# Splitting the next stage's first operands within the stage before it, at both ends of the output stage

## The chip, the cores and the metric

One core of one Trainium2 chip runs the whole program. The metric is the device time of one execution in microseconds (us), the median of several. The profile speaks of the engines as PE (TensorE), DVE (VectorE), ACT (ScalarE), POOL (GpSimd) and SP (SyncE, which here only issues DMAs).

## The reference

One transformer layer over 1024 prompt tokens and 32 sample tokens, D = 1024, float32:

```python
h = rmsnorm(x, norm1_g) * (1 + sc1) + sh1          # sh1 .. gt2 from silu(c) @ W_ada + b_ada
o = concat(retention(h @ W_in ...), hgrn2(h @ W_in ...))   # 4 + 4 heads, D_MIX = 1024
x = x + gt1 * (o @ W_out)
h = rmsnorm(x, norm2_g) * (1 + sc2) + sh2
y = sum over the 2 chosen of 16 experts: w_e * ((silu(h @ W_gate[e]) * (h @ W_up[e])) @ W_down[e])
out = rmsnorm(x + gt2 * y, final_norm_g)
```

The outputs are the normalised tokens and the mixers' new states.

## The kernel before

**Precision.** A matmul that has to be exact to float32 is made of three in the faster format `F32R`: both operands are split into a high part (ScalarE copies it, rounding) and a low part (VectorE subtracts: raw less high), and PE adds hi*hi, hi*lo and lo*hi. So each weight chunk of 128 x 1024 costs one ScalarE copy and one VectorE subtraction before PE can use it.

**Stages.** Five `Block`s follow one another, and at the end of each all engines meet: condition, mixers, output, experts, combine. No instruction of a stage starts before the last one of the stage before it, with its awaited DMAs, is done.

*Mixers* (`phase_mixers`): a loop of 4 rounds (heads), each over 9 token tiles (the sample tile first, then the 8 prompt tiles), written as a pipeline: in step i the engines work at tiles i, i-1, i-2 and so on. The gated output of a tile (`o_out`) is stored to `o_scr` in HBM, through ScalarE's queue, and the last one through SP's (`late_stores`). After the loop SP loads the first six chunks of W_out into `raw`; the engines' other work ends with the last tile.

*Output* (`phase_output`): for each of the 9 tiles in `ORDER`, PE multiplies the tile's `o` (from `o_scr`, split into `o_hi` and `o_lo`) by W_out (8 chunks `w_hi[k]`, `w_lo[:, k]`): 48 matmuls of 512 columns a tile, tile 0 chunk by chunk as the splits come, the others by halves of the output. VectorE multiplies by the gate, adds x, and normalises to `h2`; SP stores that to `h_scr`. In the second half of tile i, after its second chunk, PE turns `h2` of tile i-1 (`to_logits`) and later scores it. VectorE picks the experts per group of tiles (`choose`, `enter`), and GpSimd writes each token's number into the experts' lists with indirect DMAs (L1453, two per tile). Before tile 0's `h2` there is

```python
def norm_rows(q, rows):
    dve.wait_ge(rows_in, 48)
```

which counts three DMAs: the rows of `mod[0]`, the gain, and `mod[1]`, which lies in `raw[:, 3:6]` and is loaded only when all eight chunks are split (`lo_done`, L1407). SP's order there: o tiles 0 and 1, W_out chunks 6 and 7 (each behind a split that frees its buffer), x and modulation rows, o tile 2, gain, x tile 1, `mod[1]`, the router's weights. In tiles 4 and 5 SP also loads the first six chunks of expert 0 into `raw`, and after the last W_out matmul the other six into `more`, whose place held W_out's high parts. At its end the stage waits for these and for GpSimd's scatters.

*Experts* (`phase_experts`): 16 experts, each with 12 chunks of weights in 6 pairs (`slot_pairs`). SP loads the lists, GpSimd copies a column of them to `index` (L1883) and gathers the expert's 128 rows of `h_scr` (L1887); PE turns them, ScalarE and VectorE split them; PE runs 48 matmuls for gate and up and 24 for down. Tokens beyond 128 go in *rest* tiles of 32, which PE multiplies straight from the raw chunks (`rest_gate`, `rest_down`). SP loads pair p of the next expert as soon as pair p of this one is split (`lo_done`) and no rest tile needs it any more (`rest_pe`). Expert 0's six pairs are split at the start of the stage: ScalarE splits three, waits for x, then splits three more; VectorE two, x, one, and three more.

## Time and profile before

| | us |
|---|---|
| median of 3 runs (1151.81 to 1155.33) | 1153.13 |
| the profiled execution | 1147.19 |
| its span, first to last instruction | 1145.4 |
| mixers end, output stage begins, at | 558.76 |
| output stage ends, expert stage begins, at | 714.90 |

Busy shares of the span: PE 90%, VectorE 64%, ScalarE 52%, GpSimd 21%; mean granted TensorE clock 0.963 of full. Times in the profile count from the start of its span. A number in brackets behind a timeline row is the engine's idle time before it, with what ended that.

### The profile page before, as it was taken

Reading aid. Unit: us, or ns where it says so; the run is one execution under the profiler, and the core shown is the slowest. Engines: PE = TensorE matmul, PEld = TensorE weight load, DVE = VectorE, ACT = ScalarE, POOL = GpSimd, SP = SyncE. Lnnn points to the kernel's source line nnn. Section 1 sums busy time; section 2 is a strip of 40 time slices with the busy share of each in tenths; the row PEclk is TensorE's granted clock in tenths of the full one; section 3 lists DMA queues with packets and bytes.
Section 4 is the critical chain, followed back from the end, with each engine's and each line's share of the span. In section 5 each row is a group of like instructions: output and inputs, shape, how many; then the busy total and the mean of one; then the engine's idle time right before and its main releaser. Section 6 shows DMA issues by size and latency. Waiting matters only on the chain. (4 is left out here: it accounts for less than half of the span.)

```text
span 1145.4 us, 25894 instructions
## 1 busy us (share of the span) xinstructions
PE 1030.2 (90%) x8560; PEld 849.6 (74%) x8561; DVE 734.3 (64%) x1315; ACT 591.1 (52%) x1154; POOL 245.7 (21%) x517
## 2 busy tenths in 40 slices
PE   4699999999999999999499994699899999999926
PEld 3598889978997889888377784478677776777712
DVE  3635783377635773577656666778876675777448
ACT  5644555455534554455622211767766665667343
POOL 0004530165104530453000113100210010101060
PEclk9999999999999999999799995799999999999978
DMA  8822342053215312242553443889999997999374
GB/s 306 267 78 80 86 116 75 27 133 93 66 38 151 96 39 70 79 122 94 160 168 95 148 135 129 270 296 369 369 338 319 321 321 260 333 320 356 124 291 190
DMA packets 202253, 209.88 MB, mean 183 GB/s; under 512 B 15596, under 2 KB 169060, under 8 KB 201892
## 3 DMA queue, kind: packets, MB, share of 16 engines
q1 hardware_dynamic: 184128, 177.17, 48.8%
q0 software_dynamic: 5712, 18.23, 4.5%
q10 hardware_dynamic: 12340, 13.44, 3.4%
q8 instruction: 55, 0.90, 0.3%
q14 instruction: 18, 0.15, 0.0%
HBM read 184.72 MB, written 24.08 MB: 182 GB/s over the span
## 5 line engine op out<-in xcount | busy, mean ns | idle before, releaser
L755 POOL TENSOR_TENSOR mixers_span<-early_two_rows 128x128 f32<-128x128 f32 (+1 forms) x244 | 116.7, 511 | 0.0
L2058 DVE TENSOR_TENSOR experts_w_lo<-all_raw,experts_w_hi 128x2048 fp32r<-128x2048 f32 x48 | 109.5, 2284 | 6.4 <-ACT experts_w_hi L1939 6.4
L2058 DVE TENSOR_TENSOR experts_w_lo<-all_raw_more,experts_w_hi 128x2048 fp32r<-128x2048 f32 x48 | 108.3, 2286 | 7.0 <-ACT experts_w_hi L1939 7.0
L978 PE MATMUL early_ps_proj<-early_w_hi,early_h_hi 128*128 128x512 f32 x256 | 106.7, 417 | 0.0
L2226 PE MATMUL experts_ps_g<-experts_w_hi,experts_x_hi 128*128 128x512 f32 x256 | 104.4, 408 | 2.2 <-DVE experts_x_lo L2064 2.2
L2227 PE MATMUL experts_ps_g<-experts_w_lo,experts_x_hi 128*128 128x512 f32 x256 | 100.5, 392 | 1.7 <-issue 1.7
L980 PE MATMUL early_ps_proj<-early_w_hi,early_h_lo 128*128 128x512 f32 x256 | 101.0, 395 | 0.0
L979 PE MATMUL early_ps_proj<-early_w_lo,early_h_hi 128*128 128x512 f32 x256 | 100.8, 394 | 0.0
L2228 PE MATMUL experts_ps_g<-experts_w_hi,experts_x_lo 128*128 128x512 f32 x256 | 100.6, 393 | 0.0
L1939 ACT ACTIVATE experts_w_hi<-all_raw 128x2048 fp32r<-128x2048 f32 x48 | 91.5, 1911 | 12.8 <-DMA all_raw<-in_W_up_e_dram 8.9
L1939 ACT ACTIVATE experts_w_hi<-all_raw_more 128x2048 fp32r<-128x2048 f32 x48 | 91.6, 1913 | 4.1 <-DMA all_raw_more<-in_W_up_e_dram 3.5
L1883 POOL COPY experts_index<-experts_lists 128x1 int32 (+2 forms) x25 | 21.2, 846 | 280.2 <-PE experts_ps_x L2127 191.3
L956 PE MATMUL early_ps_proj<-early_h_hi,early_w_hi 128*128 128x352 f32 x240 | 78.2, 326 | 3.0 <-POOLq L722 2.2
L1112 DVE TENSOR_TENSOR early_w_lo<-all_raw,early_w_hi 128x1024 fp32r<-128x1024 f32 x30 | 35.6, 1221 | 69.7 <-ACT early_w_hi L773 69.7
L958 PE MATMUL early_ps_proj<-early_h_hi,early_w_lo 128*128 128x352 f32 x240 | 77.1, 321 | 0.0
L957 PE MATMUL early_ps_proj<-early_h_lo,early_w_hi 128*128 128x352 f32 x240 | 77.0, 321 | 0.0
L2226 PEld LDWEIGHTS experts_ps_g<-experts_w_hi,experts_x_hi 128*128 128x128 f32 x256 | 48.5, 189 | 14.7 <-issue 4.7
L2228 PEld LDWEIGHTS experts_ps_g<-experts_w_hi,experts_x_lo 128*128 128x128 f32 x256 | 48.4, 189 | 12.6 <-issue 2.0
L1554 PE MATMUL output_ps_o<-output_w_lo,output_o_hi 128*128 128x512 f32 (+1 forms) x144 | 56.7, 394 | 0.0
L2245 PE MATMUL experts_ps_y<-experts_w_hi,experts_h_hi 128*128 128x512 f32 x128 | 52.7, 412 | 4.4 <-DVE experts_h_lo L2092 3.1
L980 PEld LDWEIGHTS early_ps_proj<-early_w_hi,early_h_lo 128*128 128x128 f32 x256 | 48.1, 188 | 11.3
L978 PEld LDWEIGHTS early_ps_proj<-early_w_hi,early_h_hi 128*128 128x128 f32 x256 | 48.4, 189 | 10.1 <-issue 1.6
(360 smaller groups left out, 2598.4 us busy)
## 6 DMA issues: line engine op xcount, KB each, us to landing
all_raw_more<-in_W_down_e_dram SPq DMA_DIRECT2D x128, 256.0 KB, 6.0
all_raw<-in_W_gate_e_dram SPq DMA_DIRECT2D x96, 256.0 KB, 6.1
all_raw<-in_W_up_e_dram SPq DMA_DIRECT2D x96, 256.0 KB, 6.9
all_raw<-in_W_in_dram SPq DMA_DIRECT2D x32, 512.0 KB, 5.1
all_raw<-in_W_ada_dram SPq DMA_DIRECT2D x32, 512.0 KB, 5.2
condition_w_ada_in<-in_W_ada_dram SPq DMA_DIRECT2D x4, 2048.0 KB, 13.2
all_raw_more<-in_W_gate_e_dram SPq DMA_DIRECT2D x32, 256.0 KB, 3.9
all_raw_more<-in_W_up_e_dram SPq DMA_DIRECT2D x32, 256.0 KB, 4.2
```

Of the source, the lines that this page charges most:

```text
L755: last = pool.tensor_tensor(span[:, c, 0:w].rearrange("p (b l) -> p b l", l=2 * h), pairs, pairs[:, :, h - 1:h].broadcast_to([P, w // (2 * ...
L956: pe.matmul(out, whi, xhi, start=(k == 0), stop=False)
L957: pe.matmul(out, whi, xlo, start=False, stop=False)
L958: last = pe.matmul(out, wlo, xhi, start=False, stop=(k == KD - 1))
L978: pe.matmul(out, xhi, whi, start=(k == 0), stop=False)
L979: pe.matmul(out, xhi, wlo, start=False, stop=False)
L980: last = pe.matmul(out, xlo, whi, start=False, stop=(k == KD - 1))
L1939: act.activation(w_hi[:, 2 * p:2 * p + 2], raw_pair[p], ACT.Copy).then_inc(hi_done, 1)
L2058: dve.tensor_tensor(w_lo[:, 2 * p:2 * p + 2], raw_pair[p], f32(w_hi[:, 2 * p:2 * p + 2]), ALU.subtract).then_inc(lo_done, 1)
L2226: pe.matmul(out, x_hi[:, k, :], w_hi[:, c, at], start=(k == 0), stop=False)
L2227: pe.matmul(out, x_hi[:, k, :], w_lo[:, c, at], start=False, stop=False)
L2228: ins = pe.matmul(out, x_lo[:, k, :], w_hi[:, c, at], start=False, stop=(k == KD - 1))
```

## The change

Two edits of one kind, one at each end of the output stage.

*At its start.* The output stage's buffers for W_out's parts and for the o tiles get fixed places from the outset (`place`), so that the mixers' stage may write them. At the end of the mixers' stage SP loads output tile 0 from `o_scr` (behind the last projection and the tile's own store), ScalarE copies its high part and those of W_out's first three chunks (`EARLY_HIGH`), and VectorE subtracts the low part of the tile and of the first chunk. In the output stage these are left out, VectorE's memsets go behind its splits, and ScalarE's load of its table goes behind its copies.

*At its end.* The experts' `w_hi` and `w_lo` get their addresses before the output stage, where ScalarE copies all six pairs of expert 0 (`first_high`, behind the last W_out matmul) and VectorE subtracts two (`first_low`). Expert 0's chunks now raise the experts' own semaphores `slot_in`, so the stage doesn't wait for them at its end. In the expert stage ScalarE does none and VectorE four of expert 0's splits: two before x, one behind it, one behind the rest tile's product.

```diff
 W_OUT_AT = (4, 5, 0, 1, 2, 3, 4, 5)
+EARLY_HIGH = 3
...
         cleared, idle, fetched = sem("cleared"), sem("idle"), sem("fetched")
+        first_o, first_high = sem("first_o"), sem("first_high")
...
             sample_states(R - 1)
+            sp.wait_ge(proj_done, 9 * R + PRIMED)
+            sp.wait_ge(o_stored[1], 16 * (4 * (R - 1) + 1) + PRIMED)
+            sp.dma_start(s.o_raw[:, 0], s.o_scr.rearrange("(k p) t -> p k t", p=P)[:, :, 0:P]).then_inc(first_o, 16)
             late_stores(R - 1)
...
                     read_next()
+            act.wait_ge(proj_done, 9 * R + PRIMED)
+            act.wait_ge(lv_done, 9 * R + PRIMED)
+            act.wait_ge(kl_done, 9 * R + PRIMED)
+            act.wait_ge(ql_done, 9 * R + PRIMED)
+            act.wait_ge(first_o, 16)
+            act.activation(s.o_hi[:, 0], s.o_raw[:, 0], ACT.Copy).then_inc(first_high, 1)
+            act.wait_ge(fetched, 16 * 6)
+            for k in range(EARLY_HIGH):
+                act.activation(s.w_in_more[:, k], s.raw[:, W_OUT_AT[k]], ACT.Copy).then_inc(first_high, 1)
             act.wait_ge(o_stored[0], 16 * 5 * R + PRIMED)
...
                         split_next(1)
+            dve.wait_ge(first_high, 1)
+            dve.tensor_tensor(s.o_lo[:, 0], s.o_raw[:, 0], f32(s.o_hi[:, 0]), ALU.subtract)
+            dve.wait_ge(first_high, 2)
+            dve.tensor_tensor(s.w_out_lo[:, 0], s.raw[:, W_OUT_AT[0]], f32(s.w_in_more[:, 0]), ALU.subtract)
...
         raw = s.raw
-        w_rest = sb("w_hi", [P, KD - (CHUNKS - RAW), D], F32R)
+        with nc.sbuf_tensor("experts_w_hi", [P, CHUNKS, D], F32R) as s.expert_hi:
+            with nc.sbuf_tensor("experts_w_lo", [P, CHUNKS, D], F32R) as s.expert_lo:
+                pass
+        first_hi, first_lo = s.expert_hi, s.expert_lo
+        w_rest, w_lo, o_raw, o_hi, o_lo = s.w_rest, s.w_out_lo, s.o_raw, s.o_hi, s.o_lo
+        sb("w_hi_place", [P, KD - (CHUNKS - RAW), D], F32R)
         w_hi = [(s.w_in_more[:, k] if k < CHUNKS - RAW else w_rest[:, k - (CHUNKS - RAW)]) for k in range(KD)]
-        w_lo = sb("w_lo", [P, KD, D], F32R)
+        sb("w_lo_place", [P, KD, D], F32R)
...
         gain = sb("gain", [P, D])
-        o_raw = sb("o_raw", [P, 2, KD, P])
-        o_hi = sb("o_hi", [P, 2, KD, P], F32R)
-        o_lo = sb("o_lo", [P, 2, KD, P], F32R)
+        sb("o_raw_place", [P, 2, KD, P])
+        sb("o_hi_place", [P, 2, KD, P], F32R)
+        sb("o_lo_place", [P, 2, KD, P], F32R)
         x_old = sb("x_old", [P, 2, D])
...
         t_done, t_read, l_done, l_read = sem("t_done"), sem("t_read"), sem("l_done"), sem("l_read")
-        cleared, list_clear = sem("cleared"), sem("list_clear")
+        cleared, list_clear, first_split = sem("cleared"), sem("list_clear"), sem("first_split")
         route, exp_done, both_done, counted = sem("route"), sem("exp_done"), sem("both_done"), sem("counted")
...
-            o_tile(0)
+            sp.sem_inc(o_in[0], 16)
             o_tile(1)
...
                     for c in range(3):
-                        load_chunk(sp, s, 0, c, raw[:, c], prefetched)
+                        load_chunk(sp, s, 0, c, raw[:, c], s.slot_in[c // 2])
                 if i == 5:
...
                     for c in range(3, RAW):
-                        load_chunk(sp, s, 0, c, raw[:, c], prefetched)
+                        load_chunk(sp, s, 0, c, raw[:, c], s.slot_in[c // 2])
                     sp.dma_start(s.x_scr, x_dec[:, :]).then_inc(prefetched, 16)
...
             for c in range(RAW, CHUNKS):
-                load_chunk(sp, s, 0, c, s.more[:, c - RAW], prefetched)
+                load_chunk(sp, s, 0, c, s.more[:, c - RAW], s.slot_in[c // 2])
             sp.wait_ge(h_stored, 16 * NT)
-            sp.wait_ge(prefetched, 32 * CHUNKS + 16)
+            sp.wait_ge(prefetched, 16)
...
         def _(act):
-            act.preload_act_table_set("natural_log_exp_and_others")
             def o_high(i):
...
+            def first_high(p):
+                act.wait_ge(s.slot_in[p], 64)
+                act.activation(first_hi[:, 2 * p:2 * p + 2], s.slot_pairs[p], ACT.Copy).then_inc(first_split, 1)
             def exponentials(group):
...
-            for k in range(KD):
+            act.sem_inc(ohi_done, 1)
+            act.sem_inc(hi_done, EARLY_HIGH)
+            for k in range(EARLY_HIGH, KD):
                 if k >= 6:
...
                 act.activation(w_hi[k], raw[:, W_OUT_AT[k]], ACT.Copy).then_inc(hi_done, 1)
-                if k == 1:
-                    o_high(0)
+            act.preload_act_table_set("natural_log_exp_and_others")
             for i in range(NT):
...
                         exponentials(group)
+            act.wait_ge(mm_done, 2 * NT)
+            first_high(0)
             for c in range(2):
...
                 act.activation(h2_t[:, 4 * c:4 * c + 4, :], ps_t[:, 4 * c:4 * c + 4, :], ACT.Copy).then_inc(t_read, 1)
+            first_high(1)
+            first_high(2)
             exponentials(len(GROUPS) - 1)
+            for p in range(3, CHUNKS // 2):
+                if p == 5:
+                    act.wait_ge(h2_done, NT + 1)
+                first_high(p)
...
+            def first_low(p):
+                dve.wait_ge(first_split, p + 1)
+                dve.tensor_tensor(first_lo[:, 2 * p:2 * p + 2], s.slot_pairs[p], f32(first_hi[:, 2 * p:2 * p + 2]),
+                                  ALU.subtract)
             def add_bias(i):
...
+            dve.sem_inc(olo_done, 1)
+            dve.sem_inc(lo_done, 1)
+            for k in range(1, KD):
+                dve.wait_ge(hi_done, k + 1)
+                dve.tensor_tensor(w_lo[:, k], raw[:, W_OUT_AT[k]], f32(w_hi[k]), ALU.subtract).then_inc(lo_done, 1)
+            o_low(1)
             then(dve.memset(logits[:, :, :], 0.0))
...
             dve.tensor_copy(token[:, :], s.const("token")).then_inc(slots_done, 1)
-            for k in range(KD):
-                dve.wait_ge(hi_done, k + 1)
-                dve.tensor_tensor(w_lo[:, k], raw[:, W_OUT_AT[k]], f32(w_hi[k]), ALU.subtract).then_inc(lo_done, 1)
-                if k == 1:
-                    o_low(0)
-            o_low(1)
...
                         choose(group)
+            first_low(0)
             add_bias(NT - 1)
...
             dve.tensor_copy(s.slot[:, :, :], slot_f[:, :, :])
+            first_low(1)
...
         raw, raw_pair, raw_in = s.slots, s.slot_pairs, s.slot_in
-        w_hi = sb("w_hi", [P, CH, D], F32R)
-        w_lo = sb("w_lo", [P, CH, D], F32R)
+        w_hi, w_lo = s.expert_hi, s.expert_lo
+        sb("w_hi_place", [P, CH, D], F32R)
+        sb("w_lo_place", [P, CH, D], F32R)
         x_rows = sb("x_rows", [P, D])
...
-            for n in range(CH // 2):
-                sp.sem_inc(raw_in[n], 64)
             with sp.Fori(1, NE) as x:
...
-                if isinstance(x, int):
-                    act.wait_ge(raw_in[p], 64)
-                else:
-                    act.wait_ge(raw_in[p], act.snap(x * 64 + 64))
-                    act.wait_ge(used, act.snap(x * CH + (2 * p + 2 - CH)))
+                act.wait_ge(raw_in[p], act.snap(x * 64 + 64))
+                act.wait_ge(used, act.snap(x * CH + (2 * p + 2 - CH)))
                 act.activation(w_hi[:, 2 * p:2 * p + 2], raw_pair[p], ACT.Copy).then_inc(hi_done, 1)
...
             act.dma_start(s.y_scr[SLOTS:SLOTS + P, 0:P], ident).then_inc(y_stored, 16)
-            for p in range(3):
-                split(0, p)
+            act.sem_inc(hi_done, PAIRS)
             x_high(0)
...
             rest_front(0, m, none)
-            for p in range(3, PAIRS):
-                split(0, p)
             experts(act, tile)
...
-            for p in range(2):
-                split(0, p)
+            dve.sem_inc(lo_done, 2)
+            split(0, 2)
+            split(0, 3)
             x_low(0)
-            split(0, 2)
+            split(0, 4)
             rest_product(0)
-            for p in range(3, PAIRS):
-                split(0, p)
+            split(0, 5)
             experts(dve, tile)
...
         s.raw = sb("raw", [P, RAW, D])
+        with ExitStack() as places:
+            def place(name, shape, dt=F32):
+                return places.enter_context(nc.sbuf_tensor(f"output_{name}", shape, dt))
+            place("x_mid_place", [P, NP_T, D])
+            s.w_in_more = place("w_hi_in_more", [P, CHUNKS - RAW, D], F32R)
+            s.w_rest = place("w_hi", [P, KD - (CHUNKS - RAW), D], F32R)
+            s.w_out_lo = place("w_lo", [P, KD, D], F32R)
+            place("mod_place", [P, 4, D])
+            s.o_raw = place("o_raw", [P, 2, KD, P])
+            s.o_hi, s.o_lo = place("o_hi", [P, 2, KD, P], F32R), place("o_lo", [P, 2, KD, P], F32R)
         with ExitStack() as ctx2:
...
         s.x_mid = sb("x_mid", [P, NP_T, D])
-        with nc.sbuf_tensor("output_w_hi_in_more", [P, CHUNKS - RAW, D], F32R) as s.w_in_more:
-            pass
         s.more = sb("raw_more", [P, CHUNKS - RAW, D])
-        phase_output(nc, s)
         more = s.more
...
         s.row_sets = [sem(f"row_set{n}") for n in range(SET_OF[-1] + 1)]
+        phase_output(nc, s)
         phase_experts(nc, s)
```

## Rows read from the trace of the kernel before

**Rows 1.** The page of the profile, its first line.

```profile
span 1145.4 us, 25894 instructions
...
```

**Rows 2.** Stretches, us: busy time and instructions by engine, granted clock, DMA share, GB/s.

```profile
...
565.10:567.90 2.80, 2.80 (x7) 2.23 (x8) 2.80 (x3) 2.80 (x4) 0.00 (x0) 0.50 1.00 345
567.90:577.50 9.60, 9.60 (x43) 7.92 (x42) 5.09 (x5) 2.74 (x3) 0.00 (x0) 0.99 1.09 370
...
586.20:688.70 102.50, 101.45 (x548) 82.15 (x549) 66.45 (x175) 25.33 (x56) 10.08 (x8) 1.00 0.41 129
...
772.10:863.30 91.20, 85.51 (x462) 67.94 (x464) 72.65 (x55) 65.47 (x61) 12.71 (x11) 1.00 1.06 358
...
```

**Rows 3.** ScalarE's timeline at the mixers' end: start, duration, line, operation, operands, count.

```profile
...
554.51 0.36 ACT L857 ACTIVATE mixers_normed<-mixers_ps_o,mixers_norm 128x128 f32<-128x128 f32 x1
...
563.69 3.88 ACT L1485 ACTIVATE output_w_hi_in_more<-all_raw 128x1024 fp32r<-128x1024 f32 x4
...
```

**Rows 4.** All engines there: the idle time before and its releaser stand in brackets.

```profile
...
556.44 0.38 SPq L692 DMA_DIRECT2D o_scratch<-mixers_o_out  x1
558.76 1.02 SPq L1385 DMA_DIRECT2D output_o_raw<-o_scratch  x2
...
565.09 0.80 PE L1553 MATMUL output_ps_o<-output_w_hi_in_more,output_o_hi 128*128 128x512 f32 x1 [9.42 <-DVE output_o_lo L1594]
...
```

**Rows 5.** Timeline of output tile 0 and the waiting tile 1.

```profile
...
571.88 0.34 SPq L1408 DMA_DIRECT2D all_raw<-mod_scratch  x1
...
577.84 1.23 DVE L1714 TENSOR_TENSOR all_x_mid<-output_ps_o,output_mod 128x1024 f32<-128x1024 f32 x1 [4.85 <-PE output_ps_o L1555]
...
581.60 1.23 DVE L1700 SCALAR_TENSOR_TENSOR output_mod<-output_mod,output_gain 128x1024 f32<-128x1024 f32 x1 [1.27 <-DMA all_raw<-mod_scratch]
...
586.16 1.09 PE L1519 MATMUL output_ps_t<-all_consts_sb,output_h 128*128 128x128 f32 x8 [1.63 <-DVE output_h L1755]
...
```

**Rows 6.** A stretch with an idle TensorE at the mixers' end (columns as in rows 2).

```profile
...
552.00:555.00 3.00, 0.00 (x0) 0.02 (x1) 0.68 (x3) 2.77 (x8) 0.78 (x4) 0.92 0.15 44
...
```

**Rows 7.** GpSimd instructions that begin while a VectorE instruction runs, output stage.

```profile
...
666.16 1.23 DVE L1741 TENSOR_TENSOR output_h<-all_x_mid,output_mod 128x1024 f32<-128x1024 f32 x1
...
666.50 1.73 POOL L1453 DMA_INDIRECT list_scratch<-output_token,output_entry  x1 [22.13 <-DVE output_entry L1683]
...
```

**Rows 8.** The same in the expert stage: a copy of 128 indices.

```profile
...
736.61 2.28 DVE L2058 TENSOR_TENSOR experts_w_lo<-all_raw,experts_w_hi 128x2048 fp32r<-128x2048 f32 x1
736.69 2.25 POOL L1883 COPY experts_index<-experts_lists 128x1 int32 x1 [10.01 <-PE experts_ps_x L2136]
...
```

**Rows 9.** Timeline of the output stage's tail.

```profile
...
699.71 0.18 DVE L1620 TENSOR_TENSOR output_logits<-output_ps_l,output_b_route 128x20 f32<-128x20 f32 x1 [2.51 <-PE output_ps_l L1581]
...
711.59 0.17 DVE L1792 CAST all_slot<-output_slot_f 128x18 int32<-128x18 f32 x1
712.36 0.96 POOL L1453 DMA_INDIRECT list_scratch<-output_token,output_entry  x1 [0.30 <-issue]
```

**Rows 10.** Timeline of the start of the expert stage.

```profile
...
714.90 0.33 SPq L1852 DMA_DIRECT2D experts_lists<-list_scratch  x1
...
717.69 0.18 POOL L1883 COPY experts_index<-experts_lists 128x1 int32<-128x1 int32 x1 [4.36 <-DMA experts_lists<-list_scratch]
...
718.14 1.01 POOL L1887 DMA_INDIRECT experts_x_rows<-h_scratch,experts_index  x1 [0.27 <-POOL experts_index L1883]
720.84 0.40 SPq L1289 DMA_DIRECT2D all_raw<-in_W_gate_e_dram  x1
...
722.34 1.97 PE L2127 MATMUL experts_ps_x<-all_consts_sb,experts_x_rows 128*128 128x128 f32 x8 [15.48 <-DMA experts_x_rows<-h_scratch,experts_index]
...
726.50 0.79 PE L2226 MATMUL experts_ps_g<-experts_w_hi,experts_x_hi 128*128 128x512 f32 x1 [2.19 <-DVE experts_x_lo L2064]
...
```

**Rows 11.** The 25 gathers of a tile's rows (L1887): issue to landing.

```profile
...
DMA to landing us min/median/max: 4.2/6.7/8.6
```

**Rows 12.** What SP's queue waited for, 726 to 750 us: total, times, longest.

```profile
...
SPq L144 <- PE experts_ps_rest L2149: 5.4, 1, 5.4
...
```

## The prediction

> **What bounds the kernel now.** I read the page first: its span is 1145.4 us [rows 1]; the profiled execution as a whole took 1147.19 us, and the median of the runs shown is 1153.13 us. All sums here are differences made on the profiled execution, and I add them to the median. About 3.5 us (0.3%) is what a measurement of this kernel can tell from no change.
>
> Then I read the stretches [rows 2]. From 586.2 to 688.7 us TensorE is busy for 101.45 of 102.50 us, so the output stage runs at TensorE's pace once it is under way. From 772.1 to 863.3 us, inside the expert stage, it is busy for 85.51 of 91.20 us beside a DMA share of 1.06: the weights' transfers bind there and leave it 5.7 us idle. The change works on the two seams around the output stage, so I went on to the timelines of these.
>
> The first seam. The mixers' last store is issued at 556.44, the output stage begins at 558.76, and TensorE's first matmul comes at 565.09, after 9.42 us of idling that the split of output tile 0 ends [rows 4]. Tile 0's 48 matmuls end at about 577.5, where tile 1's begin. After 30 of those, TensorE turns the normalised tile 0, which VectorE hands it only at 586.1, and stands still for 1.63 us [rows 5]. VectorE in turn had waited at 581.60 for the modulation rows `mod[1]`, issued at 571.88 [rows 5]. So there are two clocks in this seam: the start of the matmuls, and the landing of the rows that tile 0's normalisation counts on.
>
> The second seam. VectorE's last instruction of the output stage is done at 711.8, GpSimd's last scatter of the lists starts at 712.36 [rows 9], and the expert stage begins at 714.90. From there one chain leads to the first expert matmul: lists, index copy (717.69), gather (718.14), transposes (722.34), splits of x, matmul at 726.50 [rows 10]. TensorE had idled 15.48 us for the gather. No link of it is a split of expert 0's weights: these run beside it.
>
> **The first part, step by step.** ScalarE is done with its last mixer tile at 554.87 [rows 3]. The early copy of the o tile (1.06 us, the time of such a copy at 562.72) and three W_out copies (four take 3.88 us, so 0.97 each [rows 3]) then end at about 559.2, if leaving the loop costs 0.3 us. Before, only the landing of the last store was awaited there, and the stage began at 558.76; with a closing of 0.4 us as there, it now begins at 559.6, 0.8 us later. VectorE's two early splits (1.2 us each) follow the last `o_out` at 556.4 and end at about 558.9, hidden. The load of the tile is issued at about 545, when the last projection ends, and lands long before 554.9; SP had nothing else to issue until 552, save the four stores of `ada_row`, which now go behind it and have 10 us of cover. TensorE starts at about 559.9, 5.2 us earlier, and VectorE's splits (1.2 us per chunk against 1.4 us of matmuls) keep ahead of it. Tile 0 ends at 572.3 and the wait in tile 1 is reached at 579.2. The memsets that are moved behind the splits (some 1.9 us) fall before the rows land, and so do the moved table load and `o_high(1)`.
>
> The landing of the rows doesn't move by 5.2 us. The DMA engines are full through this stretch (share 1.09, 370 GB/s from 567.9 to 577.5 [rows 2]). What is saved behind the stage's start is one tile of 512 KB, 1.4 us at that rate, and SP's short wait for the first two splits, which I put at 0.6 us; the later start takes 0.8 back. I take 1.2 us earlier. The bounds are 0 (the queue ends when it did) and 3.3 us (`mod[1]` is issued after the eighth split, which I place at 568.6 instead of 571.88, and lands as much earlier). So the turned tile 0 comes at about 584.9: **-1.2 us**.
>
> TensorE then waits from 579.2 to 584.9, 5.7 us instead of 1.63. At the mixers' end the granted clock fell within a stretch of 3 us without a matmul (mean 0.92 from 552 to 555 [rows 6]), that is from 2.4 to 1.2 GHz before its end, while the wait of 1.63 us left it at 1.00. After such a pause seven matmuls took 2.80 us at 0.50, and full ones take 9.60 us for 43 [rows 2]: 2.80 less 7 x 0.223 is a loss of 1.2 us: **+1.2 us** (bounds 0 and 1.2). The first part then is worth about nothing at the end of the output stage: the 5.2 us are taken back as a longer wait.
>
> **The second part.** ScalarE's six copies of expert 0 (1.9 us each) fit into its gaps of the tail: the first between the last root (692.5) and the turned tile (695.4), the rest before 711. VectorE's first early split (2.28 us [rows 8]) goes where it sat idle for 2.51 us until 699.71 [rows 9]. These cost nothing while those gaps stand; without the gap 2.28 us would come on the path.
>
> The second one, `first_low(1)`, starts behind VectorE's last cast, at 711.76 [rows 9], and ends at 714.0. It is an operation on two SBUF tiles. Where VectorE ran such an operation, GpSimd's instructions had to wait: the scatter that began at 666.50, 0.34 us into one of 1.23 us, took 1.73 us instead of 0.96 and ended 0.86 behind it [rows 7]; the index copy that began 0.08 us into a split took 2.25 us instead of 0.18, and ended with it [rows 8, 10]. The last scatter starts at 712.36, 0.6 us into `first_low(1)`; held till 714.0, it ends and lands 1.6 us later, and the whole block waits for it: **+1.6 us** (bounds 0 and 2.3, a whole split).
>
> The expert stage then begins at 716.5. VectorE's splits of pairs 2 and 3, which before could not run there, start about 0.5 us later, behind ScalarE's first DMA issue, and run back to back until 721.5. The index copy is ready at 719.3 (717.69 and 1.6), inside them. Copy and gather wait for their end: the gather begins at 721.9 instead of the 719.7 that the barrier alone would give: **+2.2 us** (bounds 0, and 4.6 for two whole splits).
>
> SP no longer waits for splits before it loads expert 1: the first pair goes out at some 717.8, where now it is issued at 720.84, when the gather has nearly landed [rows 10]. So the gather meets a full queue. Its 25 sisters landed 4.2 us after issue at best, 6.7 in the median and 8.6 at worst [rows 11]; this one now is the fastest, as 718.14 to 722.34 shows [rows 10]. I take the median: **+2.5 us** (bounds 0 and 4.4). The Trainium skill (DMA: Bandwidth & Descriptors, section on queues, rings and completion order) says that a DMA engine takes turns between the queue rows it has work for, packet by packet; by that the gather would get half of the 370 GB/s, 1.4 us more for its 512 KB, and the total below would be 5.2 us instead of 6.3. No row here isolates that.
>
> Two SBUF operands decide whether the two middle terms exist at all. The Trainium skill (SBUF — State Buffer, section "Who interferes with whom") says that a VectorE instruction with two SBUF inputs shuts out a GpSimd instruction that reads SBUF, whichever comes first keeping the port for its whole length. The trace agrees with 2.25 us against 0.18 [rows 8, 10]. By that rule the index copy could also come first by luck and hold back the split instead, and the sum would be 4.1 us.
>
> What does this part give back? Expert 1's weights come in earlier, but nobody waited for them: between 726.5 and 746 TensorE waits for no weights. And expert 2's loads hang on the raw buffers that expert 1's rest tile reads: SP waited 5.4 us for TensorE's `rest_gate` before it [rows 12]. That wait moves with TensorE, so the head start ends there and the delay stays.
>
> **Sum.** -1.2 + 1.2 + 1.6 + 2.2 + 2.5 = +6.3 us, that is 1153.5 us for an execution like the profiled one, and 1153.13 + 6.3 = **1159.4 us**.
>
> **Rivals.** (a) The port is no matter: GpSimd finds a gap both times, as it did at 718.14, where its gather and a split began together. Then -1.2 + 1.2 + 2.5 = +2.5: 1155.6 us. Against it stand rows 7 and 8. (b) The rows of tile 0 land 3.3 us earlier, and the shorter wait keeps the clock: -3.3 + 6.3 = +3.0: 1156.1 us. For it speaks that SP issues them so much earlier, against it the full queue. (c) The other side: the expert stage is bound by its transfers as a whole, and what counts is when expert 1's leave, not when expert 0's matmuls start. Then the delay of the gather is off the path and the 5.7 us of idling between 772 and 863 [rows 2] go: 1147.4 us. It decides if SP issues expert 2's first pair earlier than today's 31 us behind the stage's start, by 4 us or more. For it speaks the DMA share of 1.06, against it SP's wait of 5.4 us for TensorE [rows 12], which shows the transfers idle at that point. (d) The change does nothing: both seams are covered by waits that stay (the rows of `mod[1]`, the lists), with GpSimd's delays falling where the gather isn't yet due: 1153.1 us.
>
> **How the numbers follow.** Forecast 0.50 (own range +3.5 to +10: 1156.6 to 1163.1); (a) 0.15, (b) 0.12, (c) 0.13, (d) 0.10. Slower by over 0.3%: the forecast but for the edge where two of its terms are missing, and the upper half of (b): 0.50 + 0.06 = 0.56. Faster: (c), 0.13. Within: 0.31. The range 1152.5 to 1163.5 leaves out (c) and some 0.05 above.
>
> **What would show it.** In the profile after: TensorE's first output matmul about 5 us earlier against the stage before, then a wait of 4 us or more before the transposes of tile 0, with the clock at 0.50 behind it (else the first part gains). The last scatter of the lists longer than 1.5 us, and the index copy about 2 us long (else the two middle terms are wrong). The first gather's landing 6 us or more behind its issue (else the last one). SP's first load of expert 2 as far behind TensorE's first expert matmul as now, 19.7 us; if it comes clearly sooner, (c) holds and the prediction is wrong.

## The result and the profile after

The changed kernel takes 1157.47 us (median of 20 runs, 1153.82 to 1164.42), the kernel before 1152.64 us (20 runs beside them, 1148.64 to 1157.46). The ratio is 1.0041, with a 95% interval of 1.0028 to 1.0054: 3.2 to 6.2 us slower, 4.8 by the medians. The forecast was 1159.4 us, +6.3.

The profiled execution took 1158.61 us. Its first line, and below it the two seams, in the order of the prediction. First the mixers' end and output tiles 0 and 1, to be read beside [rows 4, 5] (timeline: start, duration, engine, line, operation, operands, idle time before and what ended it):

```profile
span 1156.8 us, 25900 instructions
```

```profile
...
559.75 2.93 ACT L950 ACTIVATE output_w_hi_in_more<-all_raw 128x1024 fp32r<-128x1024 f32 x3
559.77 0.38 SPq L694 DMA_DIRECT2D o_scratch<-mixers_o_out  x1
...
561.01 1.22 DVE L1297 TENSOR_TENSOR output_w_lo<-all_raw,output_w_hi_in_more 128x1024 fp32r<-128x1024 f32 x1
...
563.04 0.40 SPq L1408 DMA_DIRECT2D output_o_raw<-o_scratch  x1
...
563.29 0.77 PE L1588 MATMUL output_ps_o<-output_w_hi_in_more,output_o_hi 128*128 128x512 f32 x1 [4.28 <-DVEq L1727]
...
563.49 1.34 SPq L1421 DMA_DIRECT2D all_raw<-in_W_out_dram  x2
...
569.63 1.06 ACT L1513 ACTIVATE output_w_hi<-all_raw 128x1024 fp32r<-128x1024 f32 x1 [3.53 <-DMA all_raw<-in_W_out_dram]
...
573.25 0.34 SPq L1431 DMA_DIRECT2D all_raw<-mod_scratch  x1
...
583.06 1.22 DVE L1741 SCALAR_TENSOR_TENSOR output_mod<-output_mod,output_gain 128x1024 f32<-128x1024 f32 x1 [3.02 <-DMA all_raw<-mod_scratch]
...
587.62 1.92 PE L1554 MATMUL output_ps_t<-all_consts_sb,output_h 128*128 128x128 f32 x8 [4.52 <-DVE output_h L1796]
...
691.39 0.39 PE L1590 MATMUL output_ps_o<-output_w_hi,output_o_lo 128*128 128x512 f32 x1
```

The kernel before had its last W_out matmul at:

```profile
...
688.34 0.40 PE L1555 MATMUL output_ps_o<-output_w_hi,output_o_lo 128*128 128x512 f32 x1
...
```

All times here are best read from the mixers' last store. TensorE's first output matmul comes 3.52 us behind it, where it was 8.65. But the turned tile 0 comes 27.85 behind it, where it was 29.72: VectorE again waits for `mod[1]`, now for 3.02 us, and TensorE stands still for 4.52 us instead of 1.63. Of 5.1 us, 1.9 are left, and then the clock (stretches: busy time and instructions by engine, granted clock, DMA share, GB/s):

```profile
...
587.62:591.00 3.38, 3.38 (x12) 3.04 (x13) 1.07 (x1) 1.08 (x2) 0.00 (x0) 0.51 0.75 219
592.00:691.00 99.00, 97.95 (x529) 79.13 (x528) 64.65 (x172) 23.90 (x54) 10.05 (x8) 1.00 0.39 122
...
```

Behind the wait the clock is at 0.51, 1.2 GHz, for 3.4 us. So from the transposes to the end of the last W_out matmul it takes 104.16 us, where the kernel before took 102.58.

Then the tail and the expert stage's start, beside [rows 9, 10]:

```profile
...
714.71 0.18 DVE L1834 CAST all_slot<-output_slot_f 128x18 int32<-128x18 f32 x1
714.80 2.28 DVE L1655 TENSOR_TENSOR experts_w_lo<-all_raw,experts_w_hi 128x2048 fp32r<-128x2048 f32 x1
715.48 2.43 POOL L1476 DMA_INDIRECT list_scratch<-output_token,output_entry  x1 [0.30 <-issue]
719.50 0.33 SPq L1896 DMA_DIRECT2D experts_lists<-list_scratch  x1
...
719.97 2.29 DVE L2094 TENSOR_TENSOR experts_w_lo<-all_raw,experts_w_hi 128x2048 fp32r<-128x2048 f32 x1 [2.89 <-ACTq L2081]
721.32 0.40 SPq L1307 DMA_DIRECT2D all_raw<-in_W_gate_e_dram  x1
...
722.18 2.29 DVE L2094 TENSOR_TENSOR experts_w_lo<-all_raw_more,experts_w_hi 128x2048 fp32r<-128x2048 f32 x1
722.20 2.31 POOL L1925 COPY experts_index<-experts_lists 128x1 int32<-128x1 int32 x1 [4.28 <-DMA experts_lists<-list_scratch]
...
724.78 1.00 POOL L1929 DMA_INDIRECT experts_x_rows<-h_scratch,experts_index  x1 [0.28 <-POOL experts_index L1925]
...
731.69 1.97 PE L2163 MATMUL experts_ps_x<-all_consts_sb,experts_x_rows 128*128 128x128 f32 x8 [21.72 <-DMA experts_x_rows<-h_scratch,experts_index]
...
735.85 0.79 PE L2262 MATMUL experts_ps_g<-experts_w_hi,experts_x_hi 128*128 128x512 f32 x1 [2.19 <-DVE experts_x_lo L2100]
```

The last scatter and the index copy, both begun while VectorE was splitting, took 2.43 and 2.31 us instead of 0.96 and 0.18. The copy ended with its split (724.51 and 724.47), the scatter 0.83 us behind its own (717.91 and 717.08). SP's first load of expert 1 went out at 721.32, 3.46 us ahead of the gather, where it had been 2.70 us behind it. The gather landed 6.91 us behind its issue instead of 4.20. The first expert matmul comes 16.35 us behind the stage's start instead of 11.60, the start itself 27.72 us behind the last W_out matmul's end instead of 26.16.

Summed from the last store, the first seam gives back 0.29 us (132.30 to 132.01, up to the last W_out matmul's end) and the second costs 6.31 (37.76 to 44.07, from there to the first expert matmul): +6.0.

The spans of the two profiles differ by 11.4 us, though, and most of the rest has nothing to do with the change. The mixers' last store is 3.33 us later, in code that is the same. The first store of a mixer tile is already 3.30 us later, and no edited instruction runs ahead of it. First that store, then the stretch from 20 to 75 us, each in the kernel before and after:

```profile
...
122.91 0.47 ACTq L905 DMA_DIRECT2D o_scratch<-mixers_o_out  x1
...
```

```profile
...
126.21 0.47 ACTq L910 DMA_DIRECT2D o_scratch<-mixers_o_out  x1
...
```

```profile
...
20.00:75.00 55.00, 41.48 (x452) 37.88 (x451) 30.09 (x50) 32.34 (x49) 0.31 (x1) 0.94 0.71 234
...
```

```profile
...
20.00:75.00 55.00, 43.07 (x432) 39.00 (x433) 30.39 (x50) 32.67 (x49) 0.31 (x1) 0.88 0.68 224
...
```

The mean clock of this stretch is 0.94 in one and 0.88 in the other. In the 12 profiles of this study it was between 0.78 and 0.94, whatever the kernel, and the lower it was, the later the first store came, but for one: 122.6 to 122.9 us at 0.94, 124.2 and 124.3 at 0.91, 125.4 to 126.4 at 0.88, 126.0 at 0.84, 127.8 at 0.78. This alone moves single executions by up to 5 us, so the seams are compared in the profiles and not the spans.

### The profile page after: what moved, and what is told of

It is laid out like the page before. It is cut to its first block and busy times, and to the rows that moved or that the text cites. A ratio compares the mean times of both kernels' runs of the same rounds, so it can differ in the third digit from the quotient of the medians.

```text
span 1156.8 us, 25900 instructions
## 1 busy us (share of the span) xinstructions
PE 1039.9 (90%) x8560; PEld 856.4 (74%) x8561; DVE 734.6 (64%) x1315; ACT 590.7 (51%) x1154; POOL 248.7 (21%) x517
## 5 line engine op out<-in xcount | busy, mean ns | idle before, releaser
L2094 DVE TENSOR_TENSOR experts_w_lo<-all_raw,experts_w_hi 128x2048 fp32r<-128x2048 f32 x46 | 105.1, 2284 | 2.9 <-ACTq L2081 2.9
L2262 PE MATMUL experts_ps_g<-experts_w_hi,experts_x_hi 128*128 128x512 f32 x256 | 104.9, 410 | 2.2 <-DVE experts_x_lo L2100 2.2
L1978 ACT ACTIVATE experts_w_hi<-all_raw 128x2048 fp32r<-128x2048 f32 x45 | 86.0, 1912 | 19.4 <-PE experts_ps_g L2264 11.8
L1978 ACT ACTIVATE experts_w_hi<-all_raw_more 128x2048 fp32r<-128x2048 f32 x45 | 86.1, 1914 | 3.2 <-DMA all_raw_more<-in_W_up_e_dram 2.9
```

The costliest lines, as they stand in the source:

```text
L1978: act.activation(w_hi[:, 2 * p:2 * p + 2], raw_pair[p], ACT.Copy).then_inc(hi_done, 1)
L2094: dve.tensor_tensor(w_lo[:, 2 * p:2 * p + 2], raw_pair[p], f32(w_hi[:, 2 * p:2 * p + 2]), ALU.subtract).then_inc(lo_done, 1)
L2262: pe.matmul(out, x_hi[:, k, :], w_hi[:, c, at], start=(k == 0), stop=False)
```

## The experiments

Each kernel ran 11 or 12 times beside 23 to 35 runs of the kernel before. "Seam 1" is, in the profiled execution, the time from the mixers' last store to the end of the last W_out matmul, "seam 2" from there to the first expert matmul (us). The expectations count to the start of that W_out matmul (131.9 and 26.6 us in the kernel before).

| kernel | median | before | ratio, 95% interval | seam 1 | TensorE's wait in it | seam 2 |
|---|---|---|---|---|---|---|
| before | 1152.64 | | | 132.30 | 1.63 | 37.76 |
| the change | 1157.47 | 1152.64 | 1.0041 (1.0028 to 1.0054) | 132.01 | 4.52 | 44.07 |
| e1 first part alone | 1151.17 | 1152.52 | 0.9982 (0.9958 to 1.0005) | 131.81 | 4.25 | 37.90 |
| e2 second part alone | 1157.78 | 1152.52 | 1.0040 (1.0019 to 1.0061) | 133.52 | 2.12 | 43.89 |
| e3 change, fewer splits beside GpSimd | 1154.74 | 1152.52 | 1.0000 (0.9979 to 1.0020) | 132.93 | 3.93 | 40.65 |
| e4 change, loads behind the gather | 1156.23 | 1152.52 | 1.0027 (1.0008 to 1.0047) | 132.59 | 4.03 | 41.49 |
| e5 change, second part mended | 1153.60 | 1152.84 | 1.0008 (0.9991 to 1.0024) | 131.64 | 3.99 | 37.95 |
| e6 first part, own count | 1146.96 | 1152.84 | 0.9938 (0.9916 to 0.9960) | 128.26 | 2.05 | 41.19 |
| e7 before, own count | 1151.59 | 1152.84 | 0.9988 (0.9967 to 1.0009) | 131.21 | 0.48 | 37.83 |
| e8 as e6, one early copy | 1147.45 | 1152.84 | 0.9949 (0.9927 to 0.9971) | 127.96 | 2.18 | 37.81 |
| e9 first part, own count, second mended | 1147.10 | 1152.79 | 0.9960 (0.9940 to 0.9981) | 127.17 | 1.35 | 37.84 |
| e10 change, own count | 1151.97 | 1152.79 | 1.0006 (0.9984 to 1.0028) | 127.30 | 1.25 | 44.33 |

Each seam is read from one execution. Where the code up to the last W_out matmul is the same, seam 1 still differs by 1.1 to 1.3 us (132.30 and 133.52; 131.64 to 132.93 in the change, e1, e3, e4 and e5; 127.17 to 128.26 in e6, e9 and e10), so differences below that say nothing. Seam 2 is steadier: 37.76 to 37.95 us in the six profiles where neither a split nor loads stand in the gather's way, 43.89 to 44.33 in the three with the whole second part.

**Each part alone.** e1 is the change with `first_high`, `first_low` and all edits to the expert stage undone; e2 is the kernel before with only these.

> The first part alone: the early splits of output tile 0 and of W_out; the second part is undone. Theory (the forecast's steps): the matmuls start 5 us earlier behind the last store, but the turned tile 0 waits for the rows of mod[1], and the clock is at 0.50 behind the longer wait; from the mixers' last store to the last W_out matmul the execution gains 0 to 1 us (before: 131.9 us), and the whole is within 1.5 us of the kernel before. Rival 1 (the 5 us are a real gain): 4 to 5 us faster than before. Rival 2 (the early work itself lengthens the mixers' loop, whose last store came 3.3 us later in the profiled execution of the changed kernel): 3 us or more slower than before, and the last store again at about 559.8 instead of 556.4.

> The second part alone: expert 0's early splits; the first part is undone. Theory (the forecast's steps): 6.3 us slower than before: the expert stage begins 1.6 us later behind the last W_out matmul than the 26.6 us of before, and the first expert matmul comes 4.7 us later behind that (16.3 us instead of 11.6). Rival 1 (part of this is given back by the earlier loads of expert 1): 2 to 3 us slower, with the same two delays. Rival 2 (the two parts only cost together, because the mixers' end pushes the output stage's transfers): under 2 us slower.

e1: -1.4 us by the medians, with an interval that holds no change; seam 1 is 0.5 us shorter, which is not told apart from nothing. So most of the 5 us isn't a gain (rival 1). The early work doesn't lengthen the mixers' loop either (rival 2): among the four profiles with a clock of 0.94 in the first stretch the last store came at 556.44 without the first part, and at 556.51, 555.92 and 556.27 with it (e1, e5, e10). e2: +5.3 us, seam 2 longer by 6.1 (its seam 1 is 1.2 longer than before's, within the scatter). So the whole loss is the second part's. In e2 luck fell another way, to the same end:

```profile
...
722.79 0.18 POOL L1907 COPY experts_index<-experts_lists 128x1 int32<-128x1 int32 x1 [4.22 <-DMA experts_lists<-list_scratch]
722.83 2.29 DVE L2076 TENSOR_TENSOR experts_w_lo<-all_raw_more,experts_w_hi 128x2048 fp32r<-128x2048 f32 x1
...
723.25 2.75 POOL L1911 DMA_INDIRECT experts_x_rows<-h_scratch,experts_index  x1 [0.27 <-POOL experts_index L1907]
...
```

Here the index copy began 0.04 us ahead of the split and took 0.18 us; but then the gather began inside the split, and took 2.75 us instead of 1.0.

**The two costs of the second part.** e3 takes VectorE out of GpSimd's way, as far as a count could tell; e4 takes only the queue away.

```diff
 e3
-            first_low(1)
...
             gather(slice(0, 1), P, 1)
+            pool.sem_inc(lists_in, 1)
...
-            dve.sem_inc(lo_done, 2)
+            dve.sem_inc(lo_done, 1)
+            dve.wait_ge(lists_in, 17)
+            split(0, 1)
             split(0, 2)
-            split(0, 3)
             x_low(0)
-            split(0, 4)
+            split(0, 3)
             rest_product(0)
+            split(0, 4)
             split(0, 5)
 e4
+            sp.wait_ge(x_in, 16)
             with sp.Fori(1, NE) as x:
```

> Both parts, but VectorE runs no split of expert 0 beside GpSimd's scatters' end, index copy or first gather: the second early split is gone from the output stage, and in the expert stage VectorE starts its splits (now five) only when GpSimd has issued the gather. SP's loads of expert 1 are still free to go early. Theory (VectorE's splits hold GpSimd back): last scatter 1 us instead of 2.4, index copy 0.2 us instead of 2.3, the gather issued 3.8 us earlier behind the last W_out matmul; its landing still takes 6 us or more; 3 to 4 us faster than the changed kernel, 1 to 2 slower than the one before. Rival (GpSimd is late for another reason, the stage's closing or the lists' landing): no shorter index copy, within 1 us of the changed kernel.

> Both parts, but SP loads expert 1's weights only when the first gather has landed. Theory (the gather met a full queue): it lands about 4.2 us behind its issue instead of 6.9, so the first expert matmul comes 2.5 us earlier behind the stage's start (13.7 us instead of 16.35), and the whole is 2.5 us faster than the changed kernel. Rival 1 (the gather is slow by itself, for instance because the lists were just written): 6 us or more again, and no gain. Rival 2 (the early loads are worth as much as they cost): the gather lands in 4.2 us, and the time is within 1 us of the changed kernel, because the loads of expert 1 and 2 are later by as much.

In e3 the last scatter took 0.95 us and the index copy 0.18; the expert stage began 26.09 us behind the last W_out matmul, as before. But VectorE wasn't held until GpSimd had done the gather:

```profile
...
722.90 4.49 DVE L2094 TENSOR_TENSOR experts_w_lo<-all_raw,experts_w_hi 128x2048 fp32r<-128x2048 f32 x2 [6.11 <-POOLq L1945]
723.08 2.99 POOL L1928 DMA_INDIRECT experts_x_rows<-h_scratch,experts_index  x1 [0.27 <-POOL experts_index L1924]
...
```

GpSimd's signal, written behind the gather, came before its execution (722.90 against 723.08), and the gather took 2.99 us and again ended only behind the split (726.07, the first split ending at 725.19). So e3 won the scatter and the copy and lost the gather: seam 2 is 3.4 us shorter than the change's and 2.9 longer than before. The whole time shows less: 2.2 us above the kernel before by the medians, and a ratio of 1.000 whose interval ends at +2.3 us. Whether every execution of e3 holds its gather isn't known.

In e4 the scatter and the copy are held as in the change (2.44 and 2.25 us), and only the queue is gone:

```profile
...
725.02 1.01 POOL L1930 DMA_INDIRECT experts_x_rows<-h_scratch,experts_index  x1 [0.28 <-POOL experts_index L1926]
...
729.47 1.97 PE L2164 MATMUL experts_ps_x<-all_consts_sb,experts_x_rows 128*128 128x128 f32 x8 [19.26 <-DMA experts_x_rows<-h_scratch,experts_index]
...
```

The gather lands in 4.45 us instead of 6.91, and seam 2 is 2.6 us shorter. The gather is not slow by itself. In the whole time e4 is 1.6 us below the change by the ratios (1.0027 against 1.0041), which the interval tells neither from 2.5 us nor from nothing; the seam decides. Nor do the later loads cost it back in the profile (rival 2): from the first expert matmul to the end of the span it took 421.0 us in both.

**Both costs out.** e5 splits one pair early, the others behind x, and holds the loads as e4 does.

```diff
-            first_low(1)
...
-            dve.sem_inc(lo_done, 2)
-            split(0, 2)
-            split(0, 3)
+            dve.sem_inc(lo_done, 1)
             x_low(0)
-            split(0, 4)
+            split(0, 1)
+            split(0, 2)
+            split(0, 3)
             rest_product(0)
+            split(0, 4)
             split(0, 5)
...
+            sp.wait_ge(x_in, 16)
             with sp.Fori(1, NE) as x:
```

> Both parts, with both costs of the second taken out: the second early split is gone from the output stage, VectorE splits expert 0's other five pairs behind x, and SP loads expert 1's weights only when the first gather has landed. Theory (the second part costs by GpSimd's waits and by the full queue, and gains nothing): the expert stage begins 26.1 us behind the last W_out matmul and the first expert matmul 11.6 us behind that, both as before; 4 to 6 us faster than the changed kernel, within 1.5 us of the one before. Rival 1 (freed of these costs, the early copies are a gain): 2 us or more faster than before. Rival 2 (the later loads of experts 1 and 2 now bind): the same two seams, but 1.5 us or more lost between the first expert matmul and the combine stage, against 367 to 369 us so far.

Seam 2 is 37.95 us against 37.76 before: both costs are out, and nothing is gained either, since the chain over the lists and the gather is as long as it was. The copies of expert 0's weights were never on it. The whole time isn't told apart from that of the kernel before. The later loads don't show as a cost (rival 2): from the first expert matmul to the end it took 421.7 us, within the 418.9 to 422.4 of the five profiles without the second part.

**The rows of `mod[1]`.** The theory for the first part: it gave nothing because tile 0's normalisation waited for rows that only the sample tile uses. e6 is e1 with the rows on a count of their own; e7 does the same to the kernel before; e8 is e6 with `EARLY_HIGH = 1`.

```diff
-            sp.dma_start(mod[1][0:DEC], mod_row(1).broadcast_to([DEC, 3, D])).then_inc(rows_in, 16)
+            sp.dma_start(mod[1][0:DEC], mod_row(1).broadcast_to([DEC, 3, D])).then_inc(prefetched, 16)
...
-                dve.wait_ge(rows_in, 48)
+                dve.wait_ge(prefetched if q else rows_in, 16 if q else 32)
```

> The first part alone, and the rows of mod[1] count on a semaphore of their own, so that tile 0's normalisation waits only for the rows of mod[0] and the gain. Theory (those rows take back what the first part gives): VectorE's wait of 3.2 us for them goes, TensorE stands still for about 1.1 us instead of 4.25 before it turns tile 0, the clock stays at 1.00 behind it; from the last store to the last W_out matmul 127.5 to 128.5 us instead of 131.8; 5 us faster than before, 3.5 to 4 faster than the first part alone. Rival (the gain or mod[0] lands late as well, since the queue is full): the wait stays above 3 us, and less than 1.5 us is won.

> The kernel before with only that semaphore for the rows of mod[1]. Theory: VectorE's wait of 1.27 us and TensorE's of 1.63 us go to 0 and 0.4 us; 1.2 us faster than before, within what can be told from no change; so the gain of the run with the first part comes from the two together. Rival (the count alone is what matters): 4 us faster than before, as much as with the first part.

> As the run with the first part and its own count, but ScalarE copies only the first chunk of W_out in the mixers' stage, not three. Theory (these copies hold the output stage's start back by 0.7 us): the output stage begins 2.6 to 2.8 us behind the last store instead of 3.0 to 3.3, and everything behind it comes 0.3 to 0.5 us sooner; not told apart in the whole time. Rival (the copies are needed, and tile 0's matmuls then wait for their splits): tile 0 takes longer, and 1 us is lost.

In e6 VectorE no longer waits for those rows, and the clock stays up behind TensorE's shorter wait, which is 2.05 us and not the 1.1 expected:

```profile
...
581.25 1.23 DVE L1718 SCALAR_TENSOR_TENSOR output_mod<-output_mod,output_gain 128x1024 f32<-128x1024 f32 x1 [0.20 <-DMA output_gain<-in_norm_g_dram]
...
585.80 1.10 PE L1537 MATMUL output_ps_t<-all_consts_sb,output_h 128*128 128x128 f32 x8 [2.05 <-DVE output_h L1773]
...
```

```profile
...
585.70:588.70 3.00, 2.90 (x17) 2.56 (x18) 1.19 (x2) 1.09 (x2) 0.00 (x0) 1.00 0.72 225
...
```

e6 is 5.9 us faster than before and 4.2 faster than e1. Seam 1 is 128.26 us: 3.55 less than in e1, of which 1.9 stand ahead of the transposes and 1.7 are the clock (102.50 us from the transposes on instead of 104.16). So the rows did take back what the first part gives. In e7 the count alone takes 1.1 us off seam 1, within the scatter, and nothing that its interval tells apart. The first part, which by itself moves seam 1 by no more than the scatter, is worth 3.0 us more than the count alone (131.21 to 128.26) once that is mended, and 4.0 in e9. The 5.9 us of e6's whole time (interval 4.6 to 9.7) are more than the 4.0 us of its seam 1. Where the rest comes from stays open: if some executions of the kernel before have their gather held, as below, that would do it, and no run isolates it. e8's stage begins 2.84 us behind the last store instead of 3.02, and its time isn't told apart from e6's: the second and third early copies neither help nor hurt, as far as can be told.

One row of e6 was not expected. It has nothing of the second part, and still its seam 2 is 3.4 us longer than in e1:

```profile
...
717.68 4.49 DVE L2076 TENSOR_TENSOR experts_w_lo<-all_raw,experts_w_hi 128x2048 fp32r<-128x2048 f32 x2 [6.36 <-ACT experts_w_hi L1957]
717.76 3.09 POOL L1905 DMA_INDIRECT experts_x_rows<-h_scratch,experts_index  x1 [0.27 <-POOL experts_index L1901]
...
```

The gather began 0.08 us behind VectorE's first split and was held. In e1 it was 0.05 us ahead:

```profile
...
717.65 1.00 POOL L1905 DMA_INDIRECT experts_x_rows<-h_scratch,experts_index  x1 [0.27 <-POOL experts_index L1901]
717.70 4.49 DVE L2076 TENSOR_TENSOR experts_w_lo<-all_raw,experts_w_hi 128x2048 fp32r<-128x2048 f32 x2 [6.36 <-ACT experts_w_hi L1957]
...
```

So the old order carries this risk too, and a tenth of a microsecond decides. In the kernel before the two began together at 718.14, and in e7 and e8 the gather was 0.03 us ahead, all three without a loss: one of the five profiles without the second part (before, e1, e6, e7, e8) shows the loss.

**Together.** e9 joins e5 and e6; e10 is the change with only e6's edit.

> The first part with its own count for the rows of mod[1], and the second part mended (no second early split in the output stage, VectorE's five splits behind x, SP's loads of expert 1 behind the gather). Theory (the mended second part is worth nothing but guards the gather against VectorE's splits, which held it for 2 us in one of five profiles without the second part): as the first part with its own count, 1147 us, with a gather of 1.0 us that lands 4.2 to 4.5 us behind its issue; 0 to 1 us faster than that run. Rival (the later loads of expert 1 cost once the first part is a gain): 1.5 us or more slower than that run.

> The change as it is, with only the own count for the rows of mod[1]. Theory (the two seams add up): the first part's seam is shorter by 3.5 to 4 us than in the changed kernel, the second's stays 5 to 6 us longer than before; 3.5 to 4.5 us faster than the changed kernel, within 1.5 us of the kernel before (1152.6). Rival (what is won at the first seam meets a later wait of the output stage's tail, which the second part lengthens): less than 2 us faster than the changed kernel.

e9's seams are the shortest pair, 165.0 us against 170.1 before, and its gather took 1.00 us and landed in 4.31. Its time, 5.7 us below the kernel before, is that of e6 (5.9): the guard of the gather is not seen in the medians. e6 and e9 both beat both kernels. In e10 seam 1 is 5.0 us shorter and seam 2 6.6 longer than before, together +1.6, which lies in the interval of the whole (-1.8 to +3.2), beside -0.8 by the medians. It is 4.0 us below the change by the ratios (1.0006 against 1.0041), so what the first seam wins isn't lost again at the second.

## Why the prediction was right

**The first part.** Forecast: the rows of `mod[1]` land 1.2 us earlier, and the clock takes 1.2 back. Measured: 1.9 earlier, and 1.6 taken back, net -0.3 instead of 0. That the net is so near is luck in part: both sizes were too small. The clock took back more than the 1.2 that I had named as its upper bound, since it stayed at 0.51 for 3.4 us and not for 2.8. TensorE's wait was 4.52 us, not 5.7. The rows landed 9.8 us behind their issue, as before (9.7, from [rows 5]), so what counted was the issue, 2.0 us earlier behind the last store, and not the queue's end as I had reasoned. That it came no sooner is the wait of 3.53 us in the timeline above: chunk 6 of W_out was late, and with it the eighth split. My bound of 3.3 took the eighth split to follow at once. That these rows were what took back most of the 5 us is shown by e6.

**The early `first_low(1)`.** Forecast +1.6, measured +1.56, and gone in e3, e5 and e9.

**The index copy and the gather's start.** Forecast +2.2, measured +2.04: the gather started 5.28 us behind the stage's start instead of 3.24. The Trainium skill (SBUF — State Buffer, section "Who interferes with whom") says that a VectorE instruction with two SBUF inputs and a GpSimd instruction that reads SBUF exclude each other, and that the first to come keeps the port. The traces agree where VectorE comes first: 2.31 us for the copy begun 0.02 us behind a split. They don't agree where GpSimd comes first. The copy begun 0.04 us ahead of a split in e2 took 0.18 us, and the split 2.29 us like the others. In e1, e7 and e8 a gather of 1.0 us began 0.03 to 0.05 us ahead of two splits, which took 4.49 to 4.50 us together, as in e6, where the gather came second. So no split was seen to be held, and the measurement decides. What I took from the rule, 4.1 us in all if the copy comes first, was wrong: in e2 the copy came first, and then the gather was held, for 2.75 us.

**The full queue.** Forecast +2.5, measured +2.71, and e4 gives 2.46 of it back. The Trainium skill (DMA: Bandwidth & Descriptors, section on queues, rings and completion order) has the engines take turns between queue rows, from which I had worked out 1.4 us as an estimate; the measurement is nearly twice that, and decides.

**The rest.** The rival (c), that expert 1's early loads pay, fell: SP's first load of expert 2 came 21.5 us behind the first expert matmul, where it had been 19.7, because SP again waited for the rest tile, now 7.0 us against 5.4 [rows 12]. The wait and the load of the change, and the load in the kernel before:

```profile
...
SPq L145 <- PE experts_ps_rest L2185: 7.0, 1, 7.0
```

```profile
...
757.39 0.40 SPq L1307 DMA_DIRECT2D all_raw<-in_W_gate_e_dram  x1
...
```

```profile
...
746.23 0.40 SPq L1289 DMA_DIRECT2D all_raw<-in_W_gate_e_dram  x1
...
```

Rivals (a) and (d) fell with rows 2.43, 2.31 and 6.91 above, (b) with the clock at 0.51. The seams sum to +6.0, the medians to +4.8, with +6.0 inside the interval of 3.2 to 6.2. Whether the early loads give back about 1 us later on stays open: from the first expert matmul to the end of the span it took 421.0 us in the change and in e4, 421.3 in e3, 421.7 in e5, 421.4 in e9, 418.0 in e2 and 419.7 in e10, against 418.9 to 422.4 in the five without the second part.

## What to carry to other kernels

Moving work into an earlier stage pays only where that work is on the chain that sets the next stage's pace. Here it wasn't: expert 0's splits ran beside a gather that was late anyway, and W_out's were followed by a wait for rows that nobody needed yet. Before moving work, look through what a count waits for: one semaphore that counts a late transfer along with early ones had cost 3.5 us here once the first part was in. And where a short GpSimd instruction or a small gather leads the chain, keep long VectorE operations on two SBUF tiles and bulk loads away from it, for it pays the rest of the one and the queue of the other.

## What the runs showed of the hardware

A gather is held like a copy: begun 0.08 to 0.42 us into a VectorE split, GpSimd's indirect DMA took 2.75 to 3.09 us instead of 1.0 (e2, e3, e6), and ended 0.9 us behind the split's end, where the held copy ended with it. A signal that GpSimd's program gives behind an indirect DMA can come before that DMA is executed (e3), so it doesn't order VectorE behind it. The holding was seen in one direction only: a split that began just behind a gather or a copy took no longer (e1, e2, e7, e8).

In the 12 profiles, TensorE's wait ahead of tile 0's transposes was 0.48 to 2.18 us seven times, and the output stage then took 102.5 to 102.6 us from there to its last matmul; it was 3.93 to 4.52 us five times, and then it took 104.1 to 104.9, with the clock at 0.51 behind it in the change, at 0.50 over 5 us in e3, and at 0.62 over 3.4 us in e1:

```profile
...
584.10:587.50 3.40, 3.34 (x14) 2.86 (x15) 1.15 (x2) 1.09 (x2) 0.00 (x0) 0.62 0.73 216
...
```

A wait that grew from 2 to 4 us thus cost 1.5 to 2.4 us on top of itself. The longer wait wasn't always the dearer: 3.93 us in e3 went with 104.9, 4.52 in the change with 104.2.
